# Reordering the expert blocks of a mixture-of-experts layer, with the first step's weights requested before routing

### What is the reference?

```python
def hmoe(h, ...):                      # h: 1056 rows of 1024
    grp = top_1(softmax(h @ w_rg + b_rg))            # 1 of 4 groups
    ei  = top_2(softmax((h @ w_re + b_re)[grp]))     # 2 of its 4 experts
    for e in range(16):                              # D_EXPERT = 256
        a = silu(h @ w_eg[e]) * (h @ w_eu[e])
        out = out + gates[..., e:e+1] * (a @ w_ed[e])
x = x + g_m * hmoe(h2); y = rms_norm(x, final_norm_g)
```

### Which lines change?

Three of the four streams run forwards as before, but the second half of the even steps now starts at the last used block and runs backwards; blocks past the end are replaced by a repeat of the last block ahead of that backward run. As each expert has at least one block, the last block always belongs to expert 15, and the first step's second half needs no routing to know its weights. SyncE requests expert 15's gate and up matrices once the output projection is done, and the three other sets once `h2` is; after the routing it waits for the first gather and goes on with step 1. GpSimd issues the loads of the `gate_m` and `final_g` rows (1 MB) ahead of the first gather, where they stood behind the third gather. The vector engine computes the start of each block from the number of used blocks (two operations in the routing chain) and a longer formula for the row of each slot behind it.

```diff
 STREAM = STEPS // 2
-assert BLOCKS == 4 * STREAM
+assert BLOCKS == 4 * STREAM and NE > STREAM
+FAR = 2 * BLOCKS
 SLOTS = BLOCKS * BLK
...
     same = n[:, None] // DT == n[None, :] // DT
-    block_start = BLK * np.array([STREAM * (2 * (j % 2) + half) + j // 2 for half in range(2) for j in range(STEPS)])
+    block_cap = BLK * np.array([(FAR if half else j // 2) if j % 2 == 0 else STREAM * (1 + half) + j // 2 for half in range(2) for j in range(STEPS)])
+    block_shift = -BLK * np.array([1 + j // 2 if j % 2 == 0 and half == 1 else STREAM + 1 for half in range(2) for j in range(STEPS)])
     parts = {
...
                                       for of_set in range(2) for half in range(2)], axis=1),
-        "block_start": np.broadcast_to(block_start[None, :], (P, BLOCKS)),
-        "block_col": np.pad(block_start, (0, P - BLOCKS))[:, None],
+        "block_cap": np.broadcast_to(block_cap[None, :], (P, BLOCKS)),
+        "block_shift": np.broadcast_to(block_shift[None, :], (P, BLOCKS)),
+        "block_cols": np.pad(np.stack([block_cap, block_shift], axis=1), ((0, P - BLOCKS), (0, 0))),
         "token_no": (P * np.arange(TILES)[None, :] + s) * (P * np.arange(TILES)[None, :] + s < TOK),
...
 
-            sp.wait_ge(s_h2_turned, TILES)
+            sp.wait_ge(s_out_projected, TILES)
+            load_gate_up(0, 1, NE - 1, {})
             sp.wait_ge(s_h2, TILES)
             load_gate_up(0, 0, 0, {})
+            load_down(0, 1, NE - 1, {})
             load_down(0, 0, 0, {})
             sp.wait_ge(s_routed, EXPERTS_KNOWN)
 
             def fetch_gate_up(j):
                 e, is_new = {}, {}
-                for half in range(1 if j == 0 else 0, 2):
+                for half in range(2):
                     e[half] = sp.value_load(expert_i[0:1, half, j:j + 1], min_val=0, max_val=NE - 1)
...
                 e, is_new = {}, {}
-                for half in range(1 if j == 0 else 0, 2):
+                for half in range(2):
                     e[half] = sp.value_load(expert_i[0:1, half, j:j + 1], min_val=0, max_val=NE - 1)
...
 
-            fetch_gate_up(0)
             sp.wait_ge(s_xs[0], 16)
-            for j in range(STEPS):
+            fetch_gate_up(1)
+            fetch_down(1)
+            fetch_gate_up(2)
+            for j in range(2, STEPS):
                 if j + 1 < STEPS:
...
             pool.tensor_copy(place16, K("place_no"))
-            pool.tensor_copy(block16, K("block_start"))
             pool.tensor_copy(token16, K("token_no")).then_inc(s_pool_steps, 1)
             for i in range(TILES):
                 pool.wait_ge(s_h2, i + 1)
                 pool.dma_start(h2_dram[i * P:i * P + rows(i), :], h2[0:rows(i), i % 2, :]).then_inc(s_h2d[i % 2], 16)
+            pool.wait_ge(s_logits, TILES)
+            rep_rows(gate_m, 5, s_tailw)
+            pool.dma_start(final_g, a["final_norm_g"].unsqueeze(0).to_broadcast([P, D])).then_inc(s_tailw, 16)
             pool.wait_ge(s_ids_known, 1)
...
                     gather_x(j + GATHERED_BEFORE)
-                if j == 0:
-                    rep_rows(gate_m, 5, s_tailw)
-                    pool.dma_start(final_g, a["final_norm_g"].unsqueeze(0).to_broadcast([P, D])).then_inc(s_tailw, 16)
                 if j >= GATHERED_BEFORE:
...
             own.wait()
-            own.did(dve.memset(is_new_i[:, 0, 0:1], 0))
+            own.did(dve.memset(is_new_i[:, :, 0:1], 0))
             own.wait()
...
             step(dve.tensor_tensor_scan(blocks_end, K("ones")[:, 0:NE], blocks_of, 0.0, ALU.mult, ALU.add))
+            block_cols = K("block_cols", BLOCKS)
+            all_ended = blocks_end[:, NE - 1:NE]
             own.did(dve.tensor_tensor(blocks_of, blocks_end, blocks_of, ALU.subtract))
-            dve.tensor_scalar(ended[0:BLOCKS, :], blocks_end[0:BLOCKS, :], K("block_col", BLOCKS)[:, 0:1], None,
+            block_at = own.did(dve.scalar_tensor_tensor(block_col[0:BLOCKS, :], block_cols[:, 1:2], all_ended[0:BLOCKS, :], block_cols[:, 0:1],
+                                                        ALU.add, ALU.min))
+            own.did(dve.scalar_tensor_tensor(block16, K("block_shift"), all_ended, K("block_cap"), ALU.add, ALU.min))
+            own.wait(block_at)
+            dve.tensor_scalar(ended[0:BLOCKS, :], blocks_end[0:BLOCKS, :], block_col[0:BLOCKS, :], None,
                               ALU.is_le, ALU.add, accum_out=expert_col[0:BLOCKS, :]).then_inc(s_routed, 1)
...
             dve.sem_inc(s_routed, 1)
-            step(dve.tensor_scalar(row_of_slot, pair_block, float(BLK * STREAM), None, ALU.is_ge))
-            for n in (2, 3):
-                step(dve.scalar_tensor_tensor(row_of_slot, pair_block, float(n * BLK * STREAM), row_of_slot, ALU.is_ge, ALU.add))
-            step(dve.scalar_tensor_tensor(row_of_slot, row_of_slot, float(BLK - 4 * BLK * STREAM), pair_low, ALU.mult, ALU.add))
-            step(dve.scalar_tensor_tensor(row_of_slot, pair_block, 4.0, row_of_slot, ALU.mult, ALU.add))
+            flat_pick = pick2.rearrange("p n i e -> p (n i e)")
+            past_first, past_second, from_end, at_end = [flat_pick[:, n * 2 * TILES:(n + 1) * 2 * TILES] for n in range(4)]
+            own.did(dve.tensor_scalar(past_first, pair_block, float(BLK * STREAM), float(2 * BLK - 4 * BLK * STREAM), ALU.is_ge, ALU.mult))
+            own.did(dve.tensor_scalar(past_second, pair_block, float(2 * BLK * STREAM), float(BLK - 4 * BLK * STREAM), ALU.is_ge, ALU.mult))
+            own.did(dve.scalar_tensor_tensor(row_of_slot, pair_block, 4.0, pair_low, ALU.mult, ALU.add))
+            own.did(dve.tensor_scalar(from_end, pair_block, all_ended, -4.0, ALU.subtract, ALU.mult))
+            own.did(dve.tensor_scalar(at_end, pair_block, all_ended, float(-BLK * STREAM), ALU.subtract, ALU.is_ge))
+            own.wait()
+            own.did(dve.tensor_tensor(past_first, past_first, past_second, ALU.add))
+            own.wait()
+            step(dve.scalar_tensor_tensor(from_end, from_end, float(-3 * BLK), pair_low, ALU.add, ALU.add))
+            step(dve.tensor_tensor(row_of_slot, row_of_slot, past_first, ALU.add))
+            step(dve.tensor_tensor(from_end, from_end, row_of_slot, ALU.subtract))
+            step(dve.tensor_tensor(from_end, from_end, at_end, ALU.mult))
+            step(dve.tensor_tensor(row_of_slot, row_of_slot, from_end, ALU.add))
             dve.tensor_copy(slot_i[:, :], row_of_slot).then_inc(s_routed, 1)
```

More of the change, by code:

```diff
@@ L372, in hybrid_decoder_step @@
         pair_block = at16(R0 + 1300, 2 * TILES)
+        block_col = at(R0 + 1309, 1)
         col9 = at(R0 + 1352, 4, TILES)
```

### What did one profiled run look like?

How to read it: one execution, slowest core, us unless ns; L and a number is a source line. 1 busy time by engine, 2 the same in 40 slices (tenths; PEclk the granted TensorE clock), 3 DMA queues, 4 the chain that set the end, 5 groups by cost and what they waited for, 6 DMA issues and landing times. The chain is left out here.

```text
span 1142.4 us, 14982 instructions
## 1 busy us (share of the span) xinstructions
PE 1041.9 (91%) x4892; PEld 478.0 (42%) x4892; DVE 602.1 (53%) x1294; ACT 413.3 (36%) x920; POOL 123.9 (11%) x197
## 2 busy tenths in 40 slices
PE   4899999999999959979999999964999999999955
PEld 2564433344555434544444444432433333333312
DVE  2500899999899999655664133353122222222246
ACT  5421844630695431567676111120111111111113
POOL 0302000000000003530000000002011111111042
PEclk9999999999999979999999999975999999999977
DMA  8603526520500032554001121136988583776448
GB/s 341 237 12 92 221 77 249 193 77 0 111 1 1 1 100 83 147 163 84 1 1 38 37 74 74 49 126 228 388 346 335 203 311 127 271 276 227 184 160 332
DMA packets 72565, 170.81 MB, mean 150 GB/s; under 512 B 26567, under 2 KB 43063, under 8 KB 62121
## 3 DMA queue, kind: packets, MB, share of 16 engines
q1 hardware_dynamic: 57996, 122.77, 30.6%
q0 software_dynamic: 14496, 47.12, 11.4%
HBM read 237.18 MB, written 23.91 MB: 229 GB/s over the span
## 5 line engine op out<-in xcount | busy, mean ns | idle before, releaser
L1472 PE MATMUL psum<-mem 128*64 128x512 f32 x768 | 173.1, 604 | 1.5 <-ACT mem L1942 1.1
L998 PE MATMUL psum<-mem 128*128 128x512 f32 (+1 forms) x384 | 147.8, 541 | 1.4 <-DVE mem L2010 0.8
L1018 PE MATMUL psum<-mem 128*128 128x512 f32 x320 | 142.0, 599 | 0.0
L1384 PE MATMUL psum<-mem 128*128 128x512 f32 x256 | 111.1, 593 | 0.6 <-issue 0.6
L998 PEld LDWEIGHTS psum<-mem 128*128 128x128 f32 x384 | 71.7, 190 | 68.9 <-issue 57.2
L1472 PEld LDWEIGHTS psum<-mem 128*64 128x64 f32 x768 | 54.1, 139 | 102.6 <-issue 98.4
L1018 PEld LDWEIGHTS psum<-mem 128*128 128x128 f32 x320 | 60.3, 191 | 79.2 <-issue 77.9
L1496 PE MATMUL psum<-mem 128*64 128x512 f32 x384 | 89.3, 608 | 2.4 <-DVE mem L2513 2.4
L2521 DVE TENSOR_TENSOR mem<-psum,mem 128x256 f32<-128x256 f32 x24 | 10.2, 425 | 147.8 <-ACT mem L1950 147.8
L2106 DVE TENSOR_SCALAR_CACHE_REDUCE marks<-mem,top_try_low 128x384 uint16<-128x384 uint16 (+2 forms) x96 | 84.5, 942 | 0.6
L2511 DVE SCALAR_TENSOR_TENSOR mem<-psum,mem 128x1024 f32<-128x1024 f32 x24 | 30.8, 1284 | 92.6 <-PE psum L1496 92.6
(11 more groups left out here) (398 smaller groups left out, 1358.3 us busy)
## 6 DMA issues: line engine op xcount, KB each, us to landing
mem<-in_w_exp_gate SPq DMA_DIRECT2D x48, 1024.0 KB
mem<-in_w_exp_up SPq DMA_DIRECT2D x48, 1024.0 KB
mem<-in_w_exp_down SPq DMA_DIRECT2D x48, 1024.0 KB
mem<-in_w_ada SPq DMA_DIRECT2D x24, 1024.0 KB, 14.9
y_of_slot<-mem POOLq DMA_DIRECT2D x24, 512.0 KB, 4.0
mem<-in_x_prompt SPq DMA_DIRECT2D x16, 512.0 KB, 4.9
mem<-in_w_in SPq DMA_DIRECT2D x3, 2048.0 KB, 7.6
h_rows<-mem POOLq DMA_DIRECT2D x8, 512.0 KB, 2.9
```

The lines of the kernel that those rows point to most:

```text
L998: mm = pe.matmul(bank[0:rows(i), 0:width], h_t[:, k, cols(i)], w[:, k, 0:width], start=(k == 0), stop=(k == KT - 1))
L1018: mm = pe.matmul(bank[:, 0:n_t], w[:, k, c0:c0 + P], h_t[:, k, t0:t0 + n_t], start=(k == 0), stop=(k == KT - 1))
L1384: mm = pe.matmul(psum[0:r, 2 * (i % 2) + c, :], mix_t[:, k, cols(i)], w_out[:, k, c * 512:(c + 1) * 512], start=(k == 0), stop=(k == KT - 1))
L1472: mm = pe.matmul(psum[half_rows(half), 2 + u, :].rearrange("p (n f) -> p n f", n=2), x_slot_t[:, u, k, half_rows(half)], gate_up_w[2 * u + ...
```

### How long did it take before?

| | before |
|---|---|
| median of 3 runs | 1146.67 us (1146.41 to 1148.16) |
| profiled execution, own time | 1144.05 us |
| profiled execution, span | 1142.4 us |
| matrix engine (PE) busy | 1041.9 us, 91% |
| vector engine (DVE) busy | 602.1 us, 53% |
| PE busy from 780 to 800 us | 10.48 of 20 us, granted clock 0.55 |
| PE busy from 820 to 840 us | 19.60 of 20 us, transfers 403 GB/s |
| PE busy from 900 to 950 us | 50.00 of 50 us, transfers 273 GB/s |
| one expert step, start of `gate_up` to start of the next | 844.11 to 856.24 us, 12.13 us |
| one full-clock `gate_up` | 7.09 us |

### Did it help?

Run time went down by 0.53%.

The changed kernel takes 1141.2 us (median of 6 runs, 1138.65 to 1142.67) against 1146.95 us for the kernel before in the same runs: ratio 0.9947, 95% interval 0.9935 to 0.9959, a gain of 5.75 us.

A forecast was written before the change was run, and what follows sets the result against it. The matrix engine was taken as the bound, waiting only between routing and the first expert step. 3.3 us from the gather less 0.35 us of vector operations gave about 3.0 us: forecast 1143.7 us, 1141.4 to 1146.3 us in 8 of 10 cases.

The forecast's parts named there:

- The term for the gather: Between routing and first expert step: gather no longer behind 2 MB of weights, turning starts near 785.3 instead of 788.63 us, gaining 3.3 us.
- 7.2 us for 3 MB: Before the first step: 2 MB of weights plus two 0.5 MB gathers take 7.2 us at 418 GB/s, holding up the gather.
- The term for the vector operations: In the routing chain: two small added vector operations at 0.17 us each cost 0.35 us.
- everything behind shifts along: All behind the first turning: the net gain of about 3.0 us carries through to the end.
- the weights of later steps arrive under a step: From the first complete expert step on: matrix engine has hardly a gap, later weights arrive within a step's 12.13 us.
- a grant that rises no sooner: First gate-and-up group: if the clock grant still rises from half only within 795 to 799 us, half the gain goes.
- The rival of late weights in the new order: Two steps moving 7 MB each, 16.7 us against 12.13 us of work, lose some 6 us, ending near 1149.5 us; slower: 0.10.

### Why was the prediction too small?

**The main cause, as measured.** The kernel is faster above all because its second expert step starts 3.6 to 4.2 us sooner after the issue of the first gather: 22.49 and 22.94 us after it, instead of 26.52 and 26.66 us. Two chains end at that start, and the change shortens both. One is: gather, turning of its rows, first step. The other is: gather landed, then 4 MB of weights for the second step. The table gives, for each of eight traces, the times counted from the issue of the first gather (its start in the timeline taken off), and the wait for weights in front of the second step's products.

| kernel | turning starts | first group, us | second group starts | of that, wait for weights |
|---|---|---|---|---|
| before | 7.90 | 10.10 | 26.52 | none |
| before, second trace | 7.64 | 9.67 | 26.66 | 0.76 |
| before, with the rows early only | 7.84 | 8.74 | 25.37 | none |
| before, with the weights' request early only | 5.14 | 10.04 | 24.63 | 0.84 |
| changed, with the request late | 7.88 | 8.51 | 25.32 | none |
| changed, with the rows late | 4.70 | 8.46 | 25.13 | 2.97 |
| changed | 4.73 | 9.22 | 22.49 | none |
| changed, second trace | 5.41 | 8.77 | 22.94 | none |

The early request of expert 15's weights alone brings about 2.0 us, the early load of the 1 MB of `gate_m` and `final_g` rows alone about 1.2 us (which, with a first group of 8.74 us, cannot be told from the clock), and neither of them, put into the other order of blocks, brings more than about 1.5 us. What holds each of them back is the other chain. With the request late the gather is, at 7.84 and 7.88 us. With the rows late the weights are: from their request to the start of the products that wait for them, 811.20 - 794.64 = 16.56 us pass in the second trace of the kernel before, 810.61 - 793.84 = 16.77 us with the request alone early, and 807.62 - 789.91 = 17.71 us with the rows put back into the changed kernel; with both parts, 806.04 - 791.24 = 14.80 us are enough and nothing waits. The 1 MB of rows, issued by GpSimd within the first 4 us of that transfer, takes 2.5 us by an estimate from the 418 GB/s that the transfers reached. The Trainium skill (Trainium Kernel Development and Optimization, Key Constraints) states that transfers issued by the SyncE, scalar and GpSimd queues run on the same 16 DMA engines and interleave. By that, rows issued by GpSimd delay weights issued by SyncE; the wait of 2.97 us agrees.

Counted from the routing's first vector operation on, so that the uneven stretch ahead of it drops out, the two pairs of traces (the first of each kernel, and the second of each) gain the following, in us. The gating is the vector product that feeds a step's down products; the 0.31 us of the added vector operations are in the first row.

| stretch | first pair | second pair |
|---|---|---|
| routing to the start of the second step's group | 3.7 | 3.4 |
| from there to the fifth step's gating | -1.1 | 0.2 |
| from there to the last step's gating, 19 steps | 0.1 | 0.1 |
| from there to the end | 2.6 | 0.0 |
| all | 5.3 | 3.7 |

**The term for the gather was right in its mechanism, and in its size in one pair.** The forecast was that 2 MB of weights, requested just ahead of the gather, held it up, and that it would land 3.3 us sooner. The turning started 3.17 us sooner after the issue in the first pair of traces and 7.64 - 5.41 = 2.23 us sooner in the second. Only the request decides it: the waits are 7.64 to 7.90 us in all four traces with the late request, and 4.70 to 5.41 us in all four with the early one. (The prediction's 7.2 us for 3 MB counts a MB as a million bytes; three times 1024 KB at 418 GB/s make 7.5 us, and the 7 MB of its rival 17.6 us instead of 16.7 us. Neither changes the argument.)

**The term for the vector operations was right.** Forecast 0.35 us, measured 0.31 us.

**The step that failed is "everything behind shifts along".** The sum had one gain, the gather, and put every stretch behind the turning at nothing. Three things were not nothing. First, the group of products behind the turning was 0.9 us shorter in both pairs. Second, the ground for that step, that the weights of later steps arrive under a step, was read from one trace without gaps. In that trace the first group took 10.10 us, the longest of all eight, and no wait for weights shows behind it; the second trace of the same kernel, with 9.67 us, already waits 0.76 us. So the early 1 MB was priced at nothing, while it is what lets the gather's gain through: without it the changed kernel waits 2.97 us for weights and takes 1144.15 us instead of 1141.2 us and 1142.24 us. Third, and the largest in the first pair, 2.6 us lie behind the last gating. There the last down products took 3.65 us in three of the four traces with the new order of blocks, and 5.32 to 5.35 us in the fourth and in all four with the old order, which makes 1.7 of the 2.6 us. Why is open.

**The clock did not take half of the gain.** The forecast allowed for a grant that rises no sooner. The first group took 9.22 and 8.77 us with the change and 10.10 and 9.67 us before, so it was 0.9 us shorter in both pairs. But the groups with one part alone (8.46 to 10.04 us) go either way, and this is not shown to be an effect of the change. In the second step the clock went the other way: its group took 7.09 us in the first trace of the kernel before, 8.71 us in the first of the changed kernel (8.54 and 8.38 us in the second traces). These 1.6 us, less the 0.5 us by which the fourth step of that first trace ran over (12.60 us from gating to gating), are the 1.1 us lost in the first pair.

**The rival of late weights in the new order did not come.** From the first step's gating to the fifth step's, the changed kernel's two traces need 852.53 - 801.99 = 50.54 us and 50.43 us. In the old order it is 49.38 us where the clock did not fall in the second step, 50.45 us with the rows early alone, where it fell and no weights were late, and 51.18 us in the second trace of the kernel before, with such a fall and the wait of 0.76 us. From the fifth step's gating to the last one's, 19 steps, the changed kernel takes 1082.93 - 852.53 = 230.40 us and the kernel before 1082.19 - 851.66 = 230.53 us; the other traces of either order repeat these two within 0.01 us. So in these steps the order itself costs nothing and brings 0.13 us.

**What stays open.** The measured gains are 5.75 us (interval 4.7 to 7.5 us of 1146.95) and 4.5 us (interval 3.3 to 6.5 us of 1146.75). The 3.4 to 3.7 us up to the second step lie in the second interval; of the first measurement at least 1.0 us (4.7 less 3.7) lies elsewhere, and the traces show one place for it, the last down products and what follows them. Whether the new order brings their full clock or whether it was chance is not shown: no kernel with the new order alone was run, and the changed kernel itself shows both, 3.65 and 5.35 us. The 0.9 us of the first group is open in the same way.

### What carries over to other kernels?

At the head of a pipelined stage, follow each input of the second iteration back to its request, and not only those of the first; an engine without gaps in one trace may hide an input that came only just in time. When an early request makes the first iteration start sooner, the bytes queued in front of the second one's inputs become the limit, so transfers not needed until later have to leave that place in the same change. Where a clock or another chance effect moves a stretch by more than the margin, take a second trace of the same kernel before reading its slack. Before writing that everything behind a gain shifts along, give each stretch behind it its own line, and after the run compare them one by one from a common point to the end.

### What did the runs show of the hardware that was not expected?

The stretch ahead of the change, with nearly the same work in every kernel, ends at a different time in each trace: the routing's first vector operation starts between 765.00 us and 770.32 us in the eight traces, and the two traces of the kernel before alone lie 3.8 us apart (765.00 and 768.81 us). A gain of 3 us cannot be read from two absolute times here. From 400 to 450 us the mean granted clock was 0.80 in the first trace of the kernel before and 0.73 in that of the changed kernel; in their second traces it was the other way round, 0.73 and 0.80.

The clock falls also where the matrix engine is listed as busy all the time. In seven of the eight traces the grant fell from full to half shortly before or at the start of the second step's group: at the end of some 4 us of small products, just behind them, or in the wait that followed. Where there was no wait this group then took 8.35 to 9.86 us instead of 7.09 us. Only the first trace of the kernel before escaped, the one that the prediction was made from. The Trainium skill (TensorE: Matmul & The Clock Gate, Part 1) states that the point at which the clock changes varies from run to run for the same kernel. The traces agree: 10.10 against 9.67 us for the first group of the kernel before, and 3.65 against 5.35 us for the last down products of the changed kernel.
